# Sample keys and values spread over later work, x projected ahead of z, and transfers laid under z, in a one-core decoder step

**Profile.** How to read it: one execution, slowest core, us unless ns; L and a number is a source line. 1 busy time by engine, 2 the same in 40 slices (tenths; PEclk the granted TensorE clock), 3 DMA queues, 4 the chain that set the end, 5 groups by cost and what they waited for, 6 DMA issues and landing times. The chain is left out here.

```text
span 1275.5 us, 13841 instructions
## 1 busy us (share of the span) xinstructions
PE 1066.3 (84%) x4715; PEld 591.1 (46%) x4715; DVE 814.4 (64%) x1642; ACT 457.4 (36%) x808; POOL 250.6 (20%) x261
## 2 busy tenths in 40 slices
PE   1898758999999997999991556767899979689997
PEld 1675324344444443445540444544555557464442
DVE  1512876788888998379972599983434269752232
ACT  4213743466656540235550622233433223300010
POOL 0000000000000000133232277762555412000000
PEclk9998989999999998999995655678999979779999
DMA  8102014012122130320016666641433651461111
GB/s 287 41 5 96 40 45 158 20 39 102 42 102 99 43 109 25 105 105 35 25 60 146 211 196 203 202 140 40 126 108 108 181 170 34 167 206 66 66 38 37
DMA packets 74054, 128.43 MB, mean 101 GB/s; under 512 B 18740, under 2 KB 34540, under 8 KB 73476
## 3 DMA queue, kind: packets, MB, share of 16 engines
q1 hardware_dynamic: 62884, 85.38, 20.3%
q0 software_dynamic: 11104, 42.22, 10.3%
HBM read 103.23 MB, written 24.35 MB: 100 GB/s over the span
## 5 line engine op out<-in xcount | busy, mean ns | idle before, releaser
L745 PE MATMUL ps<-WA,hT 128*128 128x512 f32 x512 | 220.8, 593 | 0.1
L1135 DVE TENSOR_SCALAR_CACHE_REDUCE R<-scores,bracket 128x384 f16<-128x384 f32 (+2 forms) x192 | 168.9, 942 | 1.1
L745 PEld LDWEIGHTS ps<-WA,hT 128*128 128x128 f32 x512 | 97.0, 190 | 121.3 <-issue 121.1
L590 POOL TENSOR_TENSOR WK<-WK,pt 128x512 f16<-128x512 f16 x32 | 46.8, 1472 | 399.5 <-DVE WK L1195 399.5
L925 ACT ACTIVATE XB<-XB,bracket 32x4100 f16<-32x4100 f32 x32 | 118.6, 3707 | 0.0
L817 PE MATMUL ps<-hT,WA 128*128 128x512 f32 x256 | 112.4, 593 | 0.0
L2031 DVE CUSTOM_DVE_ANT_0 R<-ps,R 128x128 f32<-128x128 f32 (+7 forms) x64 | 46.6, 750 | 71.3 <-PE ps L1532 58.1
L1443 POOL DMA_INDIRECT hT<-in_cache_k,row_index x64 | 67.2, 1050 | 65.0 <-POOLq L1241 31.5
L1443 POOL DMA_INDIRECT hT<-in_cache_v,row_index x64 | 62.5, 977 | 66.9 <-PE ps L1590 52.5
L817 PEld LDWEIGHTS ps<-hT,WA 128*128 128x128 f32 x256 | 47.5, 190 | 55.5 <-issue 55.4
L645 PE MATMUL ps<-WA,hT 128*128 128x296 f32 x256 | 65.0, 413 | 0.4 <-ACT hT L846 0.4
(11 more groups left out here) (376 smaller groups left out, 1819.4 us busy)
## 6 DMA issues: line engine op xcount, KB each, us to landing
WA<-in_w_in SPq DMA_DIRECT2D x7, 2048.0 KB, 8.6
XB<-in_x_prompt SPq DMA_DIRECT2D x16, 512.0 KB, 7.2
out_proj<-QIT SPq DMA_DIRECT2D x32, 256.0 KB, 2.0
QIT<-out_proj SPq DMA_DIRECT2D x32, 256.0 KB, 4.0
XB<-out_proj SPq DMA_DIRECT2D x3, 2048.0 KB, 13.3
xbc_t<-R SPq DMA_DIRECT2D x8, 528.0 KB, 2.6
hT<-in_w_out SPq DMA_DIRECT2D x1, 4096.0 KB, 12.9
out_y_prompt<-R SPq DMA_DIRECT2D x8, 512.0 KB, 2.9
```

The costliest lines, as they stand in the source:

```text
L590: nc.gpsimd.tensor_tensor(OBV[par][:, 1, :, :].rearrange("p c (b t) -> p c b t", t=TD), OB[par].rearrange("p c (b t) -> p c b t", t=TD), p ...
L745: ins = pe.matmul(ps[0:m, t % 3, :], hT[:, k, t * P:t * P + m], W[:, buf, k, :], start=(k == 0), stop=(k == KT - 1))
L1135: V.tensor_scalar(junk[:, offs[n]:offs[n] + L], SC[:, offs[n]:offs[n] + L], mid[:, k:k + 1], None, ALU.is_ge, ALU.add, accum_out=cnt[:, k: ...
```

**Starting point.**

- runs of the kernel: 1280.47, 1277.76, 1274.73 us (median 1277.76)
- profiled execution, device time: 1277.28 us
- its span, first to last instruction: 1275.5 us
- mean granted PE clock: 0.901 of full speed
- busy share of the span: PE 84%, DVE 64%, ACT 36%, POOL 20%

**Computes.**

```python
h = rmsnorm(x, g_pre)
q, k, v, ga, qi, ki, wi, z, xbc, dt = split_proj(h @ w_in)
# attention group: 8 heads x 64, only the TOPK_MAX=256 keys that the indexer scores highest
prompt:  sel = top_k(index_scores(...), 256) in blocks of 128 queries; logits + bias; softmax; @ v
sample:  sel = top_k over 4096 past keys (+4 new); ksel, vsel gathered through page_table
         logits = q . ksel / 8 + rel_bias[rel_bucket(dist)]; softmax; @ vsel
att = attn(...) * silu(ga)
# state space (SSD) group: causal conv of 4 taps over the 1024 x/B/C channels, silu, scan in chunks of 128
xbc_c, conv_state = causal_conv(xbc, conv_prev, conv_w, conv_b)
y, h_final = ssd_scan(xs, dt, A, B, C, h0)
ssm = rmsnorm((y + d_skip * xs) * silu(z), g_ssm)
y_out = x + rmsnorm(concat([att, ssm]) @ w_out, g_post)
```

**Modification.** It has six parts.

1. **x ahead of z.** The transposes of the conv weights move ahead of the four projections. The x column tiles follow the gate projection directly, and z comes last in the first block. `slot_transposes` stands after x tile 1. `slot_rows` lags by `LAG` = 3 column tiles and ends under z (tiles 1, 3, 5 of z). DVE does `convolve(0)` and `convolve(1)` ahead of the page digits.
2. **Transposes.** The k tiles are transposed under z in the first block (`k_transposes`), and the q tiles at the start of the second block.
3. **Row numbers.** The 8 stores and 2 loads of row numbers move from SP's queue to POOL's, where they wait only for `s_rows`, with z tiles 6, 7 and 8 still to come on PE.
4. **Page bias.** The 32 compares and matmuls come out of the attention loop and stand in 8 groups of four at the start of the second block, each group with four matmuls of 32 output rows.
5. **Keys.** `key_logits(p)` is one query to a pair, over all 32 pairs; POOL gathers one tile to a unit instead of two.
6. **Values.** The sample softmax goes into SSD chunks 0 and 1, and the values into the SSD loop: `values(k)` takes four queries, eight matmuls of 32 output rows each, after chunks 1 to 7 and once more after the loop. POOL issues eight gathers after a chunk's skip product. `own_columns` follows at chunk 5 and after the loop.

Loads move accordingly: conv data and z for chunks 0 and 1 come in pieces, the carried states are kept where the attention's probabilities were, and half of w_out is loaded early.

```diff
+                def k_transposes(m):
+                    if m >= 2:
+                        pe.wait_ge(s_k_T_out, m - 1)
+                    for c in range(4):
+                        ins = pe.transpose(ps[:, 3 + m % 2, c * P:(c + 1) * P], knat[:, m, c * P:(c + 1) * P], ident[:, :])
+                    ins.then_inc(s_k_T, 1)
...
+                    if ct == 1:
+                        slot_transposes()
+                    if ct >= LAG:
+                        for g in range(4 * (ct - LAG), 4 * (ct - LAG) + 4):
+                            slot_rows(g)
...
+                pool.wait_ge(s_rows, 1)
+                for q in range(8):
+                    pool.dma_start(slots.rearrange("(g q) (a b) -> q a g b", g=4, b=16)[q], RWI[q:P:8]).then_inc(s_slots, 16)
+                pool.wait_ge(s_slots, 16 * 8)
...
+                        pool.dma_start(IDX[:, half, :], slots[:, half * P:(half + 1) * P].rearrange("q p -> p q")).then_inc(s_idx, 16)
...
+                    if u >= 4:
+                        gather(NG + u - 4)
...
+                    if n >= 2:
+                        for tile in range(2 * NS + NG * (n - 1), 2 * NS + NG * n):
+                            gather(tile)
...
+                def page_bias(k):
+                    pe.wait_ge(s_page_strip, 2)
+                    pe.wait_ge(s_last_hot, 4 * (k + 1))
+                    grp, t = k // 4, k % 4
+                    for j in range(4):
+                        ins = pe.matmul(ps[32 * j:32 * j + 32, 7, 256 * grp:256 * grp + 256], pstrip[:, 24 + 24 * t:56 + 24 * t], OHn[j],
+                                        start=(k == 0), stop=False, skip_group_check=True)
+                    ins.then_inc(s_slot_bias, 1)
+                for k in range(4):
+                    page_bias(k)
...
+                def values(k):
+                    if k % 4 == 0:
+                        new_values(k // 4)
                     for half in range(2):
+                        for j in range(4):
+                            n = 2 * NS + 8 * k + 4 * half + j
+                            at = 32 * (4 * j + k % 4) + 24 - 8 * (k % 4)
+                            pe.wait_ge(s_G[n % NG], 16 * (n // NG + 1))
+                            pe.matmul(ps[32 * j:32 * j + 32, 7, :], strip[half][k // 4][:, at:at + 32], G[n % NG], start=False,
+                                      stop=(half == 1 and k % 4 == 3), skip_group_check=True).then_inc(s_G_used, 1)
...
                 for n in range(NT):
                     if n + 1 < NT:
                         chunk_a(n + 1)
                     chunk_b(n)
-                    carried_state(n)
+                    if n == 0:
+                        probs_back()
+                        pe.wait_ge(s_h0_in, 16 * BD)
+                    else:
+                        carried_state(n - 1)
+                        if n == 1:
+                            pe.wait_ge(s_back_out, 5)
+                        values(n - 1)
...
+                    if p < NS:
+                        key_logits(p)
+                    if p == NS:
+                        scale_logits()
```

More of the change, by code:

```diff
@@ L566, in _ @@
                 sp.wait_ge(s_tails_stored, 16 * (BD + 1))
-                for n in range(2):
-                    sp.wait_ge(s_k_nat[n], 16)
+                sp.wait_ge(s_q_nat, 32)
             @block.gpsimd
@@ L594, in _ @@
                             ALU.mult).then_inc(s_hot_page, 1)
+                pool.wait_ge(s_rows, 1)
+                for q in range(8):
+                    pool.dma_start(slots.rearrange("(g q) (a b) -> q a g b", g=4, b=16)[q], RWI[q:P:8]).then_inc(s_slots, 16)
+                pool.wait_ge(s_slots, 16 * 8)
+                with nc.allow_non_contiguous_dma(reason="one slot to a partition"):
+                    for half in range(2):
+                        pool.dma_start(IDX[:, half, :], slots[:, half * P:(half + 1) * P].rearrange("q p -> p q")).then_inc(s_idx, 16)
             @block.tensor
@@ L1247, in build @@
         s_near_out = sem("s_near_out")
-        s_v_nat = sem("s_v_nat")
-        s_k_T = sem("s_k_T")
-        s_k_T_out = sem("s_k_T_out")
+        s_v_nat = [sem(f"s_v_nat{n}") for n in range(2)]
+        s_q_T = sem("s_q_T")
+        s_q_T_out = sem("s_q_T_out")
         s_gate_in = sem("s_gate_in")
@@ L1564, in att_pv @@
                                 ins.then_inc(s_pv, 1)
-                def page_bias(q):
-                    pe.wait_ge(s_last_hot, q + 1)
-                    for half in range(2):
-                        col = (half * NS + q) * H
-                        ins = pe.matmul(ps[:, 7, col:col + H], OHn[q % 2][:, half * P:(half + 1) * P], pbias[:, H * (q % TD):H * (q % TD) + H],
-                                        start=True, stop=True)
-                    ins.then_inc(s_slot_bias, 1)
                 def new_values(grp):
@@ new lines, in slot_logits @@
+                def slot_logits():
+                    pe.wait_ge(s_slot_logits, 1)
+                    for grp in range(2):
+                        for half in range(2):
+                            at = grp * 256 + half * P
+                            ins = pe.matmul(ps[:, 7, at:at + P], Lsb[:, half * 256 + grp * P:half * 256 + grp * P + P], ident[:, :],
+                                            start=False, stop=True, skip_group_check=True)
+                    ins.then_inc(s_slot_logits_T, 1)
@@ L1850, in _, with sample_exp @@
-                for q in range(NA - AT_NEW, NS):
-                    fill_strips(q)
+                evac_wait(act, PFILLS[NA])
+                act.wait_ge(s_pv, NA)
+                def sample_exp():
+                    act.wait_ge(s_sample_max, 2)
+                    for grp in range(2):
+                        nc.scalar.activation(SMx[:, grp, :], SMx[:, grp, :], ACT.Exp, bias=smst[:, 1, grp:grp + 1],
+                                             accum_out=smst[:, 2, grp:grp + 1]).then_inc(s_sample_exp, 1)
@@ L2002, in finish_block, with sample_normalise @@
+                def sample_normalise():
+                    dve.wait_ge(s_sample_exp, 2)
+                    V.reciprocal(smst[:, 3, :], smst[:, 2, :]).then_inc(s_sample_inverse, 1)
+                    dve.wait_ge(s_sample_inverse, 1)
+                    for grp in range(2):
+                        V.tensor_scalar(SMx[:, grp, :], SMx[:, grp, :], smst[:, 3, grp:grp + 1], None, ALU.mult).then_inc(s_sample_normed, 1)
                 def finish_block(n):
```

609 lines of the change are left out of this document (304 added, 305 removed).

**Effect.** The kernel now needs 5.7% less time.

The changed kernel takes **1205.68 us** (median of 4 runs, 1204.42 to 1207.56) against 1278.86 us before (4 runs, 1274.73 to 1280.47). The ratio is 0.9434, with a 95% interval from 0.9406 to 0.9461. That is 73 us less. The forecast was 1192 us with a range of 1164 to 1236, so the time lies inside, 14 us above the point. The profiled execution has a span of 1205.7 us, against 1275.5 before.

What follows compares the result with a forecast made beforehand. DVE was taken to bound the attention's first half and the SSD chunks, PE the attention's second half. Terms -7 + 12 - 106 - 15 + 29 + 2 = -85 on 1277.3 us gave 1192 us, range 1164 to 1236.

Steps and rivals of the forecast that it cites:

- The nearer of the two rows: Row numbers at the first block's end: POOL's plain stores, 0.54 us for 128 rows, 0.52 for 32, so all hidden.
- the price of a round: Start of second block: each page-bias round takes 2.9 to 3.8 us, the four rounds standing first 12 us in all.
- DVE sets the pace from first to last, but only just: Attention: DVE's 171 us of work bounds every pair, with PE at 88% of DVE's time in block 7.
- The +8 for the low clock: Attention, blocks 2 and 3: 8 us added because PE at 1.2 GHz needs 5 to 7 us a pair, DVE 4.4 to 4.7.
- its own refutation: Forecast wrong if DVE has gaps in the attention, page-bias rounds exceed 4 us, or POOL's row-number work exceeds 20 us.
- `values(0)` comes about 24 us after the stage begins: SSD: first values follow two chunks, softmax and transposes back, their tiles already gathered in the attention.
- the ring's delay: SSD: eight buffers need 13.2 us from first use to the next group's last tile, giving a period of 10.3 us.
- Gathers covered: Rival: landings overlap with SSD chunks and key work gets cheaper, SSD 90 and attention 175, total 1170 us; chance 0.18.
- Slower than before: Rival: row-number transfers at 15 ns an element, +112 us at the first block's end, total 1304 us; chance 0.03.
- row numbers late: Rival: 8192 separate elements at 7.4 ns each on POOL, +50 us at the first block's end, total 1242; chance 0.13.
- The low clock stays: Rival: PE at 1.2 GHz in half of attention blocks 2 to 4 and SSD chunks, +23 +7, total 1222; chance 0.14.
- by that rule all chunks would run slow: SSD: a matmul loop waiting for a DMA at every step returns to the slow clock at every step.

Runs made afterwards that it cites:

- k6: Changed kernel with the ten row-number transfers issued by SP again, behind its last z store, instead of POOL: 1215.95 us.
- k12: Changed kernel with seven of the eight rounds of page bias at the start of block 2 left out: 1197.89 us.
- k9: Changed kernel with DVE's key work ahead of the evacuation of the pair before, except in each block's first pair: 1195.04 us.
- k2: Changed kernel with PE's wait for the loaded states moved from ahead of SSD chunk 2 to its first use, behind chunk 1: 1199.63 us.
- k8: Changed kernel with the last 56 gathers of sample values fetching rows of 1 KB in place of 2 KB: 1205.63 us.
- k5: Changed kernel with the skip product of every SSD chunk made by DVE instead of POOL: 1204.81 us.
- k4: Changed kernel without the last 56 of 64 gathers of sample values; each group takes the tiles of group 0 again: 1179.18 us.
- k11: Changed kernel without 56 of the 64 gathers of sample keys; the products reuse the first eight tiles, masks stay on POOL: 1203.20 us.

**Why the prediction was right, and where it was off.**

**End of the first block: right, term by term.** z's last product ends at 676.9 (forecast 676), the gate's bank costs 3.49 us (3.5), the choice of sample keys 8.88 (about 10), the barrier 681.5 (682). k6 shows that the -7 us and 3 more hang on POOL's queue. The rivals on late row numbers took 7.4 or 15 ns an element for the two transposing loads. They held POOL's queue for 3.66 us and landed 6.4 and 6.7 us after their issue, so that 8192 elements took 8.4 us at most, 1.0 ns each. The nearer of the two rows, POOL's plain stores, was the right one. The Trainium skill has in "DMA: Bandwidth & Descriptors", in the table of "Rules for kernel authors", one descriptor an element for a last dimension that isn't contiguous; at this size it shows in no wait.

**Start of the second block: right in kind, too dear.** +4.1 in place of +12, just outside the bounds of +5 and +20. The failed step is the price of a round: 2.9 to 3.8 us were put down, it is 2.57. Two handovers add 0.2 us to 1.28 and 1.08 us, not 0.6 or more; and the 3 us that were added for further handovers are not there. k12 has 8.9 us for seven rounds, three of them open, so the other four cost little.

**Attention: the sum was right and the sentence under it was wrong.** "DVE sets the pace from first to last, but only just" failed at "only just". DVE's work comes out as summed: products 51.5, sums 40.6, maxima 45.8, evacuations 17.5 us in the profile against 53, 40, 47 and 17. In blocks 0 to 3 it holds: 15.2 us for the first four pairs, 3.8 each (forecast 3.9). In blocks 4 to 7 it does not: a pair of block 6 takes 8.0 us, not some 6.6, and "DVE over 90% busy in both halves" came out as 99% and 79%. DVE needs 79% of the time there and PE 78%; with two engines nearly full and ACT between them, a ring of waits costs what neither has in its sum. The +8 for the low clock was meant for another cause. The prediction put it on blocks 2 and 3, which were granted 0.90 and 0.91. Blocks 4 to 7 were granted 0.84 to 0.94, and k9 took 12 us out of them, with the clock rising to 0.94 over the stretch. What the prediction named as its own refutation, gaps of DVE in the attention, came, but from order on the queues more than from the clock, and not from POOL.

**Values and own columns out of the way: -12.7 for -15**, two us of transposes are left.

**SSD: the largest miss, +45 for +29.** The 119.2 us fall into 31.1 to the first value, 70.6 for the six periods from `values(0)` to `values(6)`, and 17.5 from there to the end. The forecast had 24, 62, 13, and 4 for the clock. Two steps failed. First, "`values(0)` comes about 24 us after the stage begins" has no wait for a load in it. The conv rows, 3.1 us of wait, had lain under the values and own columns, which the same prediction had just moved away for a gain of 15; the states had, by the code, 4.6 us of wait before and now have 9.4. The cover was counted once and its loss not at all. With one line, k2 has the first value 24.1 us after the stage begins, and 6 us come back. Second, the period: 11.8 us in place of 10.3. It was worked out from the ring's delay, 13.2 us from the first use to the last landing. But POOL's own work for a chunk is eight issues and a skip product, 8 x 1.25 + 1.2 = 11.2 us, more than the 10.3, and in the train POOL never waits for a buffer. A gather's price stood in the earlier trace rows, and the sum was not made. k8 shows that bytes have next to no part in it, and k5 that the ring is close behind. Of the last term, 4 us of low clock, little came: the clock fell once, behind the 9.37 us wait.

**The rivals.** *Gathers covered* fell, by 31 us of stage in k4. *Slower than before* and *row numbers late* fell with the POOL rows. *The low clock stays* fell where it was sharpest: the SSD stretch above has PE at 1.00, its 2.4 GHz level, while it waits for gathers again and again, 0.3 to 1.3 us at a time, and is busy for 63.9 of 70 us. Only behind the one long wait, the 9.37 us ahead of chunk 2, did it fall: 0.87 between 934 and 944, and the first four transposes took 1.12 us, which take 0.66 in the next chunks. The rule that was weighed there (the Trainium skill, "TensorE: Matmul & The Clock Gate", "HAM oscillation - how this bites in real kernels") is told of a loop that waits longer at each step than it computes, so it does not reach this one, and "by that rule all chunks would run slow" read too much into it. The attention did rise from 0.50, but stayed below full clock.

**The balance.** The rounds with their handovers (8 us) and the sample's part (4.4 us) came out cheaper than forecast; the attention (9.5), the stretch behind it (2.3) and SSD (16) dearer. Of the 4.4 us 1.4 are the place where the SSD row ends; the 2 us that were put down for `own_columns(1)` do not show. Part of the one hid part of the other, and 15 us of span were left. The direction and the main term, DVE's work spread over the whole attention, were right for the reason given. That the total came within 14 us of the point is in part luck, as errors of 13 us one way and 28 the other met.

**What to carry to other kernels.**

Work that is spread over a later stage has a second price: whatever lay under it loses its cover. List the loads that were issued while the moved work ran, and put the first use of each beside its landing. Where two engines are both to be near 80% busy, don't stop at the greater sum: follow one item round through every queue, and let the engine with independent work do that work before the step that waits, except where another engine is waiting for the step. And sum the issuing engine's own time for a group of gathers before reasoning with rings and landings.

**What the runs showed of the hardware.**

Indirect gathers of 128 rows issued back to back on POOL stand 1.25 us apart with rows of 2 KB and of 1 KB alike (189 and 107 GB/s). Single issues grow from 0.95 to 1.63, 1.78 and 1.98 us; these three (948.52, 974.39, 987.31) begin within 0.5 us of the same 1.2 us instruction of DVE, L2123 (948.11, 974.13, 987.24). The reverse was seen too: DVE's product L2167 took 1.80 and 2.12 us in two chunks where it takes 0.68.

```profile
980.59 1.80 DVE L2167 TENSOR_TENSOR scores<-scores,R 128x512 f32<-128x512 f32 x1
...
1005.50 2.12 DVE L2167 TENSOR_TENSOR scores<-scores,R 128x512 f32<-128x512 f32 x1
```

Both times POOL began its skip product within 0.5 us of it (980.78 and 1006.00). That this is the cause, in either direction, is argued from the times alone. In the attention, by k11, gathers lengthen DVE's products by 2% at most. And two loads of 4096 separate elements each cost POOL's queue 3.66 us of issue and SP's 2.66, and landed 6.4 to 6.7 us after their issue from POOL and 4.0 to 5.9 from SP.

In the SSD stage PE's granted clock stayed at 1.00 through ten waits for gathers of 0.3 to 1.3 us in 70 us, and was 0.87 in the 10 us behind a wait of 9.37 us.
